# A quarter of each expert weight unit's subtraction moved from VectorE to GpSimd

### What is the reference?

```python
g_val, g_idx = lax.top_k(jax.nn.softmax(g_logits, axis=-1), 1)
...
for e in range(N_EXPERTS):                     # 16
    act = jax.nn.silu(hf @ w_gate[e]) * (hf @ w_up[e])       # w_gate, w_up: 1024 x 512
    out = out + combine[:, e:e + 1] * (act @ w_down[e])      # w_down: 512 x 1024
```

### What does the change do?

Of each unit in the expert stage VectorE subtracts columns 0 to 767, and GpSimd columns 768 to 1023 of the same unit, after the same semaphore. TensorE and the loads wait for both. Units before the expert stage are as they were.

```diff
+VECTOR_COLUMNS = 768
...
+        unit_tail = Signal("expert_unit_tail_split")
...
                         sp.wait_ge(unit_split.sem, SPLIT_BEFORE + PER_SLOT * freed)
+                        sp.wait_ge(unit_tail.sem, PER_SLOT * freed)
                     expert_weights(i, group)
...
                 pe.wait_ge(unit_split.sem, u + 1)
+                pe.wait_ge(unit_tail.sem, u - SPLIT_BEFORE + 1)
...
                 dve.wait_ge(unit_high_made.sem, u + 1)
                 s, q = stream_slot(j // PER_SLOT), j % PER_SLOT
-                low_of(unit_lo[:, u % UNITS, :], ring[:, s, q * UNIT:(q + 1) * UNIT], unit_hi[:, u % UNITS, :])\
+                c = slice(0, VECTOR_COLUMNS)
+                low_of(unit_lo[:, u % UNITS, c], ring[:, s, q * UNIT:(q + 1) * UNIT][:, c], unit_hi[:, u % UNITS, c])\
                     .then_inc(unit_split.sem, 1)
...
+            for j in range(GROUPS * GROUP_UNITS):
+                u = SPLIT_BEFORE + j
+                pool.wait_ge(unit_high_made.sem, u + 1)
+                s, q = stream_slot(j // PER_SLOT), j % PER_SLOT
+                c = slice(VECTOR_COLUMNS, UNIT)
+                unit_tail.fire(G.tensor_tensor(unit_lo[:, u % UNITS, c], ring[:, s, q * UNIT:(q + 1) * UNIT][:, c],
+                                               unit_hi[:, u % UNITS, c].bitcast(F32), ALU.subtract))
```

### Where does the old version spend its time?

How to read it: one execution, slowest core, us unless ns; L and a number is a source line. 1 busy time by engine, 2 the same in 40 slices (tenths; PEclk the granted TensorE clock), 3 DMA queues, 4 the chain that set the end, 5 groups by cost and what they waited for, 6 DMA issues and landing times.

```text
span 986.8 us, 11334 instructions
## 1 busy us (share of the span) xinstructions
PE 855.6 (87%) x4398; PEld 684.7 (69%) x4398; DVE 567.3 (57%) x875; ACT 455.3 (46%) x718; POOL 65.9 (7%) x115
## 2 busy tenths in 40 slices
PE   0999788799978877998999669999999999999991
PEld 0677686667768656996774468888877777777770
DVE  0183564318356447763332656444557888888885
ACT  2225454322545435463221225344446777777762
POOL 1213002021300200002110000000000000000000
PEclk9999897999989798998558779999999999999996
DMA  9365224326222241542010164255446998998941
GB/s 257 120 231 91 90 98 82 128 59 232 84 98 87 106 155 37 171 171 85 1 44 0 44 255 171 103 218 191 171 171 243 353 341 322 359 341 317 363 172 43
DMA packets 72964, 162.94 MB, mean 165 GB/s; under 512 B 28496, under 2 KB 40784, under 8 KB 68816
## 3 DMA queue, kind: packets, MB, share of 16 engines
q1 hardware_dynamic: 63440, 155.96, 44.9%
q10 hardware_dynamic: 9312, 5.74, 2.7%
q0 software_dynamic: 160, 0.52, 0.2%
HBM read 161.17 MB, written 1.05 MB: 164 GB/s over the span
## 4 chain that ended last, share of the span: by engine, by line
PE 81%; DVE 9%; ACT 5%; issue 2%; SPq 1%; DMA 1%; POOL 0%; ACTq 0%; DVEq 0%; POOLq 0%
PE bank L734 14%; PE bank L1085 12%; PE bank L1087 11%; PE bank L1086 11%; PE bank L757 4%; PE bank L758 4%; PE bank L759 4%; PE bank L789 3%; PE bank L773 2%; PE bank L774 2%; PE bank L775 2%; PE bank L1026 2%; PE bank L806 2%; DVE unit_low L1203 2%; PE bank L1066 2%
## 5 line engine op out<-in xcount | busy, mean ns | idle before, releaser
L1203 DVE TENSOR_TENSOR unit_low<-weight_ring,unit_high 128x1024 fp32r<-128x1024 f32 x256 | 310.2, 1225 | 151.6 <-ACT unit_high L1677 148.7
L1677 ACT ACTIVATE unit_high<-weight_ring 128x1024 fp32r<-128x1024 f32 x256 | 269.1, 1064 | 178.6 <-PE bank L1087 121.4
L1085 PE MATMUL bank<-unit_high,sorted_high 128*128 128x512 f32 x320 | 129.6, 405 | 5.4 <-DVE unit_low L1203 5.3
L1086 PE MATMUL bank<-unit_low,sorted_high 128*128 128x512 f32 x320 | 126.9, 397 | 0.0
L1087 PE MATMUL bank<-unit_high,sorted_low 128*128 128x512 f32 x320 | 126.8, 396 | 0.0
L757 PE MATMUL bank<-tokens_high,unit_high 128*128 128x256 f32 x320 | 93.2, 291 | 5.8 <-DVE unit_low L1203 5.8
L734 PE MATMUL bank<-weight_ring,normed_T 128*128 128x296 f32 (+4 forms) x320 | 94.3, 453 | 1.7 <-DVE normed_T L1199 1.7
L758 PE MATMUL bank<-tokens_low,unit_high 128*128 128x256 f32 x320 | 91.5, 286 | 0.0
L759 PE MATMUL bank<-tokens_high,unit_low 128*128 128x256 f32 x320 | 91.4, 286 | 0.0
L734 PEld LDWEIGHTS bank<-weight_ring,normed_T 128*128 128x128 f32 x320 | 60.2, 190 | 31.4 <-issue 15.9
L1085 PEld LDWEIGHTS bank<-unit_high,sorted_high 128*128 128x128 f32 x320 | 60.5, 189 | 24.6 <-issue 5.6
(11 more groups left out here) (255 smaller groups left out, 1179.0 us busy)
## 6 DMA issues: line engine op xcount, KB each, us to landing
weight_ring<-in_w_gate SPq DMA_DIRECT2D x16, 2048.0 KB, 7.7
weight_ring<-in_w_up SPq DMA_DIRECT2D x16, 2048.0 KB, 8.1
weight_ring<-in_w_down SPq DMA_DIRECT2D x16, 2048.0 KB, 8.1
weight_ring<-in_w_in SPq DMA_DIRECT2D x12, 2048.0 KB, 8.6
weight_ring<-in_w_out SPq DMA_DIRECT2D x6, 2048.0 KB, 7.9
weight_ring<-in_w_in SPq DMA_DIRECT2D x4, 1536.0 KB, 8.4
weight_ring<-in_w_in SPq DMA_DIRECT2D x4, 1024.0 KB, 7.4
weight_ring<-in_w_in SPq DMA_DIRECT2D x2, 1184.0 KB, 8.2
```

The source lines that it names most:

```text
L1085: pe.matmul(dst[:, :], t_hi, w_hi, start=first, stop=False)
L1086: pe.matmul(dst[:, :], t_hi, w_lo, start=False, stop=False)
L1203: return V.tensor_tensor(out_, whole, high.bitcast(F32), ALU.subtract)
L1677: return nc.scalar.activation(out_, in_, func, **kw)
```

### How fast was the old version?

| what | value |
|---|---|
| median of 3 runs | 991.34 us (989.31 to 993.34) |
| the profiled execution, its own time | 988.63 us |
| its span | 986.8 us |
| TensorE matmul busy | 855.6 us (87%) |
| VectorE busy | 567.3 us (57%) |
| ScalarE busy | 455.3 us (46%) |
| GpSimd busy | 65.9 us (7%) |
| 750 to 950 us: busy TensorE, VectorE, ScalarE, GpSimd | 195.1, 171.4, 148.3, 0 us |
| 750 to 950 us: subtractions of units on VectorE | 129, median 1226 ns |
| 750 to 950 us: DMA share, rate | 0.90, 337 GB/s |
| 750 to 950 us: granted TensorE clock | 1.00 |
| one unit on TensorE there, first matmul to first matmul (802.97 to 804.35 us) | 1.38 us |
| waits of the weight loads for VectorE's `unit_low`, 600 to 975 us | 325.4 us in 44 waits |

### What happened to the run time?

The kernel now needs 1.1% more time.

| | before | after |
|---|---|---|
| median, runs side by side | 992.34 us (4 runs) | 1003.26 us (4 runs) |
| ratio to before, 95% interval | | 1.0114 [1.0089, 1.0139] |
| the profiled execution, its own time and its span | 988.63, 986.8 us | 1003.17, 1001.3 us |
| first product of an expert unit to first put back (double window) | 587.4 to 747.6: 160.2 us | 588.0 to 749.0: 161.0 us |
| first put back to the last one (three single windows, 144 units) | 219.5 us | 232.6 us |

What follows compares the result with a forecast made beforehand. TensorE was taken to set the pace, with little to spare. Rounds losing 2 to 10 us, plus 3 to 8 us of queue, less 1 us of waits, made about 10 us: 1001 us, range 992 to 1015.

Steps and rivals of the forecast that it cites:

- the margin: Expert stage's three-buffer loop: 0.1 to 0.26 us of slack, from one sample unit, before a later unit delays TensorE.
- first term: Single windows: later low halves lose 0.05 to 0.2 us per round of three units, 48 rounds, 2 to 10 us.
- second term: VectorE and GpSimd in series: their queue, when activations push VectorE back, may add 3 to 8 us.
- The two engines exclude each other: Expert-stage subtractions: VectorE and GpSimd, reading two SBUF operands each, run one behind the other; GpSimd ends 0.59 us after VectorE.
- The delay of a unit: Expert stage: a unit's low half takes 0.95 + 0.59 = 1.54 us instead of 1.23, 0.31 us more.
- What a round of three units loses: Last three windows: 0.31 us more against 0.1 to 0.26 us margin loses 0.05 to 0.2 us per round, 2 to 10 us.
- The shared path's own queue: VectorE and GpSimd share 1.40 us a unit, just above TensorE's 1.38; queueing may add 3 to 8 us.
- What shorter work on VectorE gives: TensorE's waits for low halves, 600 to 975 us: faster subtraction gives at most about 4 us; 1 us counted.
- The double window has room: First window of the expert stage, 2.8 us a unit: room for both the longer loop and the shared path.

### Why was the prediction right?

The change took 10.9 us more (1003.26 against 992.34 us, ratio 1.0114 [1.0089, 1.0139]). The main cause: VectorE's and GpSimd's subtractions, each with two operands in SBUF, run one behind the other. The low half of a unit is complete 1.56 us after both start, where VectorE alone took 1.23 us, and with three unit buffers TensorE gets the units late: in the three single windows the median distance from unit to unit went from 1.40 to 1.50 us. With GpSimd's work replaced by writes of the same length the kernel took 988.84 us; with VectorE's replaced by a one-operand instruction of the same length, 991.04 us, and GpSimd's instruction fell from 1486 to 739 ns. The kernel before took 991.23 us beside them. The forecast of 1001 us had this mechanism; the margin that it took off its first term was mostly not there, and its second term was not measured apart, so the near hit of the sum is in part luck.

- **The two engines exclude each other.** The prediction read this from one pair in the first layer, 0.73 us alone and 1.59 us under VectorE, ending 0.59 us after it. It held for the whole stage: a median of 1511 ns, ending 0.60 us after VectorE in the median. The Trainium skill, in "SBUF — State Buffer", section "Who interferes with whom", says that a VectorE instruction with two SBUF inputs contends with a GpSimd instruction that reads SBUF and not with one that only writes, nor, outside VectorE's two-port modes, where VectorE has at most one SBUF input. The runs agree on all three: 1511 ns, two writes of 0.31 us inside VectorE's 0.96, and 739 ns.
- **The delay of a unit.** Predicted 0.31 us, measured 1.56 - 1.23 = 0.33. Left out was the way of the signal: TensorE's weight load followed VectorE's end by 0.05 us at the least before, and GpSimd's end by 0.11 us in the changed kernel, up to 0.06 us more.
- **What a round of three units loses** (one unit through each buffer). Predicted 0.05 to 0.2 us, by taking off a margin of 0.1 to 0.26 us that one sample unit seemed to have; that makes 2 to 10 us. The three single windows grew by 13.1 us, 0.27 us in each of 48 rounds, and single units there went from 1.38 to 1.46 to 1.53 us. With 896 columns on VectorE and 128 on GpSimd a unit was ready 0.18 us later than before, and these windows grew by 7.1 us, 0.15 us a round. That is about 80% of either delay (60 to 70% if the signal's 0.06 us is added), where the prediction expected 16 to 65% of 0.31 us to come through: most of the margin was not there. The distance between VectorE's end and TensorE's first matmul in the sample (0.26 us) is largely the way of the signal and the weight load. In the kernel before the sample's weight load began at 804.14, 0.05 us after VectorE's end at 804.09, which is the shortest such distance in the single windows:

```profile
804.14 0.19 PEld L1085 LDWEIGHTS bank<-unit_high,act_high 128*128 128x128 f32 x1
```

- **The shared path's own queue** (a unit takes about 1.40 us of the two engines in series, TensorE 1.38 us). Predicted 3 to 8 us. The queue was there: in the 144 units of the single windows 55 of VectorE's subtractions began while GpSimd was still at the unit before, and were held for 11.3 us in all. What that adds to the time was not measured apart. The longer loop could explain the whole loss, as 48 times 0.33 us is 15.8 us, already above the 13.1 measured. How the 13.1 us divide between the two terms stays open. If they are the loop's alone, its term was too small and the queue's made up for it, and the sum of 10 us came out by two errors that cancelled. At 512 columns each the queue does set the pace: units came 1.70 us apart and the kernel took 1030.75 us.
- **What shorter work on VectorE gives.** Predicted 1 us of waits saved, at most 4. With GpSimd only writing, so that nothing is held, the kernel was 0.21% faster than before [0.05%, 0.37%], 2 us; with VectorE reading one operand it was 0.08% faster, within the noise. In the changed kernel none of it is left.
- **The double window has room.** Predicted because each unit feeds twice the matmuls there, about 2.8 us. It grew by 0.8 us of 160.
- **A third engine's semaphore.** Not priced. With the signal and its waits, but only two columns zeroed on GpSimd, the kernel took 990.04 us, no more than before. GpSimd's signal came first there; the 0.06 us that it takes longer when it comes last make at most 48 times 0.06, 2.9 us, an estimate that no run tested.

### What carries over to other kernels?

Before work is moved from VectorE to GpSimd, count the SBUF operands on both sides: a two-operand subtraction here went in series with GpSimd's, and the share moved (0.27 us off VectorE) came back as 0.60 us behind it. Where few buffers go round between engines, price a change by the time from the freed buffer to the full one, and expect most of it to be lost in every round: an engine with 43% idle time was still on this path. A gap between one engine's end and the next one's start is margin only as far as it is longer than the shortest such gap of the trace, since the signal's own way is in it.

### What did the runs show of the hardware?

- The held instruction loses less than it waits: GpSimd's 256 columns end 0.60 us after VectorE, though alone they take 0.74 us, and 128 columns end 0.32 us after it (1.09 to 1.41 us), though the shortest took 0.456 us. So about 0.14 us of its time pass while it is held. To make it wait for VectorE by a semaphore instead costs 0.08 + 0.74 = 0.82 us, and took this kernel from 1003.26 to 1032.78 us, where VectorE's next was also held more often, in 91 of 144 units against 55.
- Whichever of the two subtractions starts first holds the other. When both waited for one semaphore VectorE started about 0.04 us sooner: of the 83 units of the single windows in which the two started within 0.1 us of each other, VectorE was held in one. Where GpSimd was still at the unit before, VectorE was held in its turn, and ended 0.82 us after GpSimd in the median (alone it takes 0.96 us).
- A VectorE instruction that reads one SBUF tensor and one PSUM bank and writes 512 columns overlapped GpSimd's subtraction for 0.57 us; the two took 0.73 and 0.74 us, their times alone.
- TensorE's weight load began 0.052 us after VectorE's end at the shortest, and 0.113 us after GpSimd's.
- A GpSimd subtraction took 0.456 us at 128 columns and 0.74 us at 256, 2.2 ns a column and 0.17 us besides; VectorE took 0.96, 1.09 and 1.23 us at 768, 896 and 1024.
